# Keys' stage in another order on four engines, and w_kv, x and the first two z tiles in halves

### Which function is being tuned?

```
z = rms_norm(h, g) @ w_in                       # h: 16 meta tokens + 1024 tokens, D = 1024
u_pool, c_q, c_kv, k_rope = split(z)            # 512, 384, 256, 32
y_pool = multiscale_pool(u_pool)                # causal means over 2, 4, 8, 16, then w_pool per group
q  = rms_norm(c_q) @ w_q_b                      # 8 heads x (64 + 32)
kv = rms_norm(c_kv) @ w_kv_b                    # 8 heads x (64 keys + 64 values)
k  = [rms_norm(k_nope), rope(rms_norm(k_rope))] # per head
o  = causal_attention(q, k, v)
h  = h + concat(y_pool, o) @ w_out
h  = h + (silu(g @ w_gate) * (g @ w_up)) @ w_down   # g = rms_norm(h), D_FF = 2816
```

### What was edited?

The second half of w_kv no longer waits behind the whole of x tile 0: w_kv goes in four transfers, x tiles 0 and 1 in two each, and the pair of tiles 2 and 3 in one transfer per tile. The splits on ScalarE and VectorE follow in the same order, and TensorE runs z tiles 0 and 1 in halves over k. In the keys' stage the operations are the same, and their order on ScalarE, VectorE, GpSimd and TensorE differs.

```diff
-BLOCKS = [(0,), (1,), (2, 3), (4, 5), (6, 7, 8)]
+BLOCKS = [(0,), (1,), (2,), (3,), (4, 5), (6, 7, 8)]
+IN_HALVES = (0, 1)
...
+        X_HALVES = [(0, 0), (1, 0), (0, 1), (1, 1)]
...
+            load_w_kv(0)
             sp.dma_start(cols[:, :], io["columns"]).then_inc(cols_landed, 16)
-            sp.dma_start(w_kv[0][2][:, :, :], io["w_kv"][0]).then_inc(w_kv_landed[0], 16)
-            load_x(0)
-            sp.dma_start(w_kv[1][2][:, :, :], io["w_kv"][1]).then_inc(w_kv_landed[1], 16)
-            load_x(1)
+            load_x(0, 0)
+            load_w_kv(1)
+            load_x(1, 0)
+            load_w_kv(2)
+            load_x(0, 1)
+            load_w_kv(3)
+            load_x(1, 1)
             load_x(2)
             load_x(3)
+            load_x(4)
             load_w(T_Q)
             load_w(T_Q + 1)
-            load_x(4)
+            load_x(5)
...
@@ gpsimd @@
             key_rope(0)
+            query_heads()
             key_rope(1)
-            query_heads()
+            gain_weights()
             key_rope(2)
-            gain_weights()
             key_rope(3)
...
             key_rope(7)
-            split_lo(T_MIX)
             windows(1)
             key_rope(8)
             windows(2)
+            split_lo(T_MIX)
             windows(3)
...
@@ scalar: values(t) @@
+                if t == V_EARLY:
+                    a.wait_ge(w_used, T_POOL + 2)
...
@@ scalar @@
             key_squares(0)
             values(0)
-            query_roots()
             key_root(0)
             key_squares(1)
+            query_roots()
+            split_hi(T_POOL, block=0)
             values(1)
-            key_root(1)
-            split_hi(T_POOL, block=0)
             key_squares(2)
             split_hi(T_POOL, block=1)
+            key_root(1)
             kT_high(0)
             key_root(2)
-            values(2)
             split_hi(T_POOL, block=2)
             key_squares(3)
+            values(2)
+            values(3)
+            key_root(3)
+            kT_high(1)
+            key_squares(4)
             split_hi(T_POOL, block=3)
-            kT_high(1)
-            key_root(3)
-            values(3)
-            key_squares(4)
-            split_hi(T_POOL + 1, half=0)
+            split_hi(T_POOL + 1)
             kT_high(2)
             key_root(4)
-            split_hi(T_POOL + 1, half=1)
...
@@ vector @@
             key_sums(0)
-            d.wait_ge(root_ready, 2)
-            d.reciprocal(fac[:, QN0:N_FAC], fac[:, QN0:N_FAC]).then_inc(fac_ready, 1)
             key_norm(0)
+            key_sums(1)
+            query_inverses()
             values_low(0)
-            key_sums(1)
-            key_norm(1)
-            values_low(1)
             split_pool_lo(0)
             key_sums(2)
-            split_pool_lo(1)
+            values_low(1)
+            key_norm(1)
             kT_low(0)
             key_norm(2)
+            key_sums(3)
             values_low(2)
-            key_sums(3)
+            split_pool_lo(1)
+            values_low(3)
             kT_low(1)
             key_norm(3)
-            values_low(3)
+            split_pool_lo(2)
             key_sums(4)
...
             qT_low(1)
-            split_pool_lo(2)
             split_pool_lo(3)
-            for t in range(6, NT + 1):
-                key_sums(t)
-                kT_low(t - 2)
-                key_norm(t)
-                pool_input(t - 6)
-            kT_low(NT - 1)
-            pool_input(POOL_GROUPS - 1)
+            kT_low(4)
+            pool_input(0)
+            key_sums(6)
+            key_norm(6)
+            kT_low(5)
+            key_sums(7)
+            pool_input(1)
+            key_norm(7)
+            kT_low(6)
+            key_sums(8)
+            pool_input(2)
+            key_norm(8)
+            pool_input(3)
+            kT_low(7)
             values_low(4)
...
@@ tensor @@
-            z_tile(0)
-            z_tile(1)
+            z_half(0, 0)
+            z_half(1, 0)
+            z_half(0, 1)
+            z_half(1, 1)
             z_tile(2)
...
             key_turn(0)
+            keys(3)
             values(2)
-            keys(3)
+            values(3)
             key_turn(1)
-            values(3)
+            keys(4)
             query_turn(0)
-            keys(4)
+            keys(5)
             key_turn(2)
-            keys(5)
+            values(4)
+            keys(6)
             key_turn(3)
+            keys(7)
             query_turn(1)
             norm_row()
-            for t in range(6, NT + 1):
-                keys(t)
-                key_turn(t - 2)
-                pool_in(t - 6)
-            key_turn(NT - 1)
-            pool_in(POOL_GROUPS - 1)
-            values(4)
+            key_turn(4)
+            pool_in(0)
+            key_turn(5)
+            pool_in(1)
+            keys(8)
+            key_turn(6)
+            pool_in(2)
+            key_turn(7)
+            pool_in(3)
             values(5)
             key_turn(NT)
             values(6)
```

More of the change, by code:

```diff
@@ L134, in x_pieces @@
 def x_pieces(b):
-    if b == 0:
-        return [(slice(KT // 2 * i, KT // 2 * (i + 1)), slice(0, OWN)) for i in range(2)]
+    if b in IN_HALVES:
+        return [(slice(KT // 2 * i, KT // 2 * (i + 1)), slice(0, BLOCK_W[b])) for i in range(2)]
     return [(slice(0, KT), columns_of(t)) for t in BLOCKS[b]]
@@ L367, in build @@
         tables_landed = sem("tables_landed")
-        w_kv_landed = [sem(f"w_kv_landed{i}") for i in range(2)]
+        w_kv_landed = [sem(f"w_kv_landed{i}") for i in range(KT // 2)]
         w_k_landed = sem("w_k_landed")
         w_v_landed = sem("w_v_landed")
-        x_landed = [sem(f"x_landed{b}") for b in range(N_BLOCKS)]
+        x_landed = [[sem(f"x_landed{b}_{i}") for i in range(2 if b in IN_HALVES else 1)] for b in range(N_BLOCKS)]
         x_own_landed = sem("x_own_landed")
@@ L545, in load_x_rows, with load_x, load_w_kv @@
                   .then_inc(x_rows_landed[i], 16)
-            def load_x(b):
-                sp.dma_start(x_parts[b][2][:, :, :], io[f"x{b}"]).then_inc(x_landed[b], 16)
-            sp.dma_start(cols[:, :], io["columns"]).then_inc(cols_landed, 16)
-            sp.dma_start(w_kv[0][2][:, :, :], io["w_kv"][0]).then_inc(w_kv_landed[0], 16)
-            load_x(0)
-            sp.dma_start(w_kv[1][2][:, :, :], io["w_kv"][1]).then_inc(w_kv_landed[1], 16)
-            load_x(1)
+            def load_x(b, half=0):
+                k = x_pieces(b)[half][0] if b in IN_HALVES else slice(0, KT)
+                sp.dma_start(x_parts[b][2][:, k, :], io[f"x{b}"][:, k, :]).then_inc(x_landed[b][half], 16)
+            def load_w_kv(quarter):
+                k = slice(2 * (quarter % 2), 2 * (quarter % 2) + 2)
+                sp.dma_start(w_kv[quarter // 2][2][:, k, :], io["w_kv"][quarter // 2][:, k, :])\
+                  .then_inc(w_kv_landed[quarter], 16)
+            load_w_kv(0)
+            sp.dma_start(cols[:, :], io["columns"]).then_inc(cols_landed, 16)
+            load_x(0, 0)
[5 more added lines that the diff above has]
+            load_x(1, 1)
             load_x(2)
             load_x(3)
+            load_x(4)
             load_w(T_Q)
             load_w(T_Q + 1)
-            load_x(4)
+            load_x(5)
             sp.dma_start(w_k[2][:, :, :], io["w_kvb"][:, :, 0:HEADS * NOPE]).then_inc(w_k_landed, 16)
@@ L722, in split_hi @@
                 elif n == T_Q + 1:
-                    a.wait_ge(x_lo_ready, len(x_pieces(0)))
+                    a.wait_ge(x_lo_ready, X_HALVES.index((0, 1)) + 1)
                 elif hi_slot(n) in HI_MID:
@@ L752, in split_x, with split_x_half, split_w_kv @@
             def split_x(b):
-                a.wait_ge(x_landed[b], 16)
+                a.wait_ge(x_landed[b][0], 16)
                 for k, c in x_pieces(b):
                     a.activation(x_parts[b][0][:, k, c], x_parts[b][2][:, k, c], ACT.Copy).then_inc(x_hi_ready, 1)
[L757 to L762, removed]
+            def split_x_half(b, half):
+                k, c = x_pieces(b)[half]
+                a.wait_ge(x_landed[b][half], 16)
+                a.activation(x_parts[b][0][:, k, c], x_parts[b][2][:, k, c], ACT.Copy).then_inc(x_hi_ready, 1)
+            def split_w_kv(quarter):
+                a.wait_ge(w_kv_landed[quarter], 16)
+                if quarter == 0:
+                    a.wait_ge(cols_landed, 16)
+                hi, lo, raw = w_kv[quarter // 2]
+                for k in range(2 * quarter, 2 * quarter + 2):
+                    c = C_ATTN + k
+                    a.activation(hi[:, k % 4, :], raw[:, k % 4, :], ACT.Copy, scale=cols[:, c:c + 1])\
                         .then_inc(w_kv_hi_ready, 1)
@@ L806, in _ @@
             split_w_kv(0)
-            split_x(0)
+            split_x_half(0, 0)
             split_w_kv(1)
-            split_x(1)
+            split_x_half(1, 0)
+            split_w_kv(2)
+            split_x_half(0, 1)
+            split_w_kv(3)
+            split_x_half(1, 1)
             split_x(2)
@@ L813, in _ @@
```

(79 more changed lines are left out.)

### Where does the old version spend its time?

The page is one execution under the profiler, slowest core; times in us unless marked ns, Lnnn a source line. Parts: engine busy times, 40 slices in busy tenths (PEclk is TensorE's granted clock), DMA queues, the critical chain, the costliest instruction groups (busy, mean ns, idle before and its releaser), DMA issues.

```text
span 246.1 us, 3558 instructions; the slowest of 8 cores (244.2 to 246.1 us)
## 1 busy us (share of the span) xinstructions
PE 228.4 (93%) x1305; PEld 197.1 (80%) x1305; DVE 196.8 (80%) x294; ACT 169.5 (69%) x235; POOL 62.9 (26%) x63
## 2 busy tenths in 40 slices
PE   6299999999777989999999999899999999999994
PEld 6299999898556878779997868688888888888983
DVE  1548997689979875879997689699988969969782
ACT  2467979867885443489998498789929749577540
POOL 1000033029939386003567473000000000000000
PEclk9769999999999999999999999999999999999999
DMA  5999999818100005469607779999999999999602
GB/s 96 297 323 338 301 324 309 290 51 298 45 0 0 4 1 157 186 189 258 238 0 254 257 202 292 329 342 334 337 332 336 341 341 344 342 324 342 249 0 85
DMA packets 10001, 55.93 MB, mean 227 GB/s; under 512 B 1360, under 2 KB 1616, under 8 KB 4608
## 3 DMA queue, kind: packets, MB, share of 16 engines
q1 hardware_dynamic: 9952, 55.67, 69.3%
q0 software_dynamic: 32, 0.03, 0.1%
HBM read 55.18 MB, written 0.52 MB: 226 GB/s over the span
## 4 chain that ended last, share of the span: by engine, by line
PE 73%; DVE 12%; ACT 5%; DMA 3%; POOL 3%; issue 3%; SPq 0%; ACTq 0%
PE ps L1456 20%; PE ps L1458 19%; PE ps L1457 19%; DMA x_raw<-in_x 3%; DVE w_lo L1080 3%; PE ps L1733 3%; PE ps L1743 3%; DVE w_lo L1066 1%; PE ps L1714 1%; DVE kT_lo L1252 1%; POOL win L669 1%; PE ps L1711 1%; PE ps L1715 1%; ACT w_hi L746 1%; PE ps L1606 1%
## 5 line engine op out<-in xcount | busy, mean ns | idle before, releaser
L1080 DVE TENSOR_TENSOR w_lo<-w_raw,w_hi 128x2048 fp32r<-128x2048 f32 x32 | 73.1, 2327 | 6.9 <-ACT w_hi L746 6.9
L746 ACT ACTIVATE w_hi<-w_raw 128x2048 fp32r<-128x2048 f32 (+2 forms) x44 | 72.5, 1685 | 2.5 <-DMA w_raw<-in_w 2.5
L1456 PE MATMUL ps<-w_hi,gT_hi 128*128 128x512 f32 (+1 forms) x96 | 36.6, 381 | 1.4 <-DVE w_lo L1080 0.8
L679 POOL TENSOR_TENSOR w_lo<-w_raw,w_hi 128x2048 fp32r<-128x2048 f32 (+1 forms) x7 | 29.9, 4270 | 30.3 <-ACT w_hi L746 30.3
L1458 PE MATMUL ps<-w_hi,gT_lo 128*128 128x512 f32 (+1 forms) x96 | 35.9, 374 | 0.0
L1457 PE MATMUL ps<-w_lo,gT_hi 128*128 128x512 f32 (+1 forms) x96 | 35.8, 373 | 0.0
L1456 PEld LDWEIGHTS ps<-w_hi,gT_hi 128*128 128x128 f32 x96 | 18.1, 188 | 5.1 <-DVE w_lo L1080 1.3
L1458 PEld LDWEIGHTS ps<-w_hi,gT_lo 128*128 128x128 f32 x96 | 18.1, 188 | 3.4
L1457 PEld LDWEIGHTS ps<-w_lo,gT_hi 128*128 128x128 f32 x96 | 18.1, 189 | 3.1
L1456 PE MATMUL ps<-w_kv_hi,x_hi 128*128 128x288 f32 (+1 forms) x64 | 19.2, 300 | 0.0
L1457 PE MATMUL ps<-w_kv_lo,x_hi 128*128 128x288 f32 (+1 forms) x64 | 18.9, 295 | 0.0
(11 more groups left out here) (215 smaller groups left out, 558.8 us busy)
## 6 DMA issues: line engine op xcount, KB each, us to landing
w_raw<-in_w SPq DMA_DIRECT2D x39, 1024.0 KB, 14.9
x_rows<-in_x_rows SPq DMA_DIRECT2D x7, 512.0 KB, 8.4
w_raw<-in_w SPq DMA_DIRECT2D x3, 768.0 KB, 17.8
x_raw<-in_x SPq DMA_DIRECT2D x2, 1024.0 KB, 14.9
w_kv_raw<-in_w_kv SPq DMA_DIRECT2D x2, 576.0 KB, 8.4
x_raw<-in_x SPq DMA_DIRECT2D x1, 1104.0 KB, 22.2
x_raw<-in_x SPq DMA_DIRECT2D x1, 576.0 KB, 8.5
x_raw<-in_x SPq DMA_DIRECT2D x1, 512.0 KB, 12.0
```

The source lines that it names most:

```text
L679: pool.tensor_tensor(w_lo[s][:, 0:w], w_raw[s][:, 0:w], w_hi[hi_slot(n)][:, 0:w].bitcast(F32), ALU.subtract).then_inc(w_lo_on_pool, 1)
L746: last = a.activation(w_hi[hi_slot(n)][:, c], w_raw[s][:, c], ACT.Copy, scale=gain)
L1080: last = d.tensor_tensor(w_lo[s][:, 0:w], w_raw[s][:, 0:w], w_h[:, 0:w].bitcast(F32), ALU.subtract)
L1456: pe.matmul(out, l_h, r_h, start=first, stop=False)
```

### How fast was the old version?

| | |
|---|---|
| time, median of 3 runs | 249.11 us (248.59 to 249.59) |
| profiled execution, its own time | 248.16 us |
| its span on the slowest core | 246.1 us |
| spans of the 8 cores | 244.2 to 246.1 us |
| busy: PE, PEld | 228.4 us (93%), 197.1 us (80%) |
| busy: DVE, ACT, POOL | 196.8 us (80%), 169.5 us (69%), 62.9 us (26%) |
| moved by DMA | 55.93 MB, mean 227 GB/s |
| chain that ended last | PE 73%, DVE 12%, ACT 5%, DMA 3%, POOL 3%, issue 3% |

### What did the forecast say?

The prediction took TensorE's late start in the opening and its waits in the keys' stage (54 to 96 us) as the bounds: 249.1 - 1.8 - 1.5 = 245.8 us, between 243.6 and 248.6.

### Did it help?

Faster: a run takes 1.5% less time than it did.

| | before | after |
|---|---|---|
| time, median of the comparison | 249.35 us | 245.47 us |
| ratio of the two | | 0.985, 95% interval 0.9815 to 0.9885 |
| profiled execution, its own time | 248.16 us | 245.33 us |
| its span on the slowest core | 246.1 us | 243.6 us |
| mean granted clock, by core | 0.985 to 1.000 | 0.997 to 1.000 |

A forecast was written before the change was run, and what follows sets the result against it.

The forecast's parts named there:

- The opening starts about 2.7 us sooner and z tile 2 2.1 us sooner: Opening: first matmul near 9 us instead of 11.69; z tile 2 ready at 18.0 us, starting 2.1 us earlier.
- 1.8 us of it are kept: Opening: 1.8 us of tile 2's 2.1 us earlier start survive the full-bandwidth stream of squares' rows behind it.
- 1.5 us come from the stage: Keys' stage: reordering wins 1.5 of TensorE's 4.8 us of waits for low parts of keys and pool weights.
- Both gains carry through: Behind the keys' stage: attention and FFN are released by what precedes them, so 1.8 and 1.5 us both count.
- The strongest way to the other side: Keys' stage: delayed key norms make last turns wait about 0.5 us longer, opening gain vanishes, 251 us; slower 0.11.

### Why was the prediction right in its sum and wrong in its parts?

**The main cause.** The kernel is faster because the keys' stage waits less: with its new order alone, and the old opening, the kernel took 245.09 us beside 248.07 (0.987), as much as with the full change (0.985 and, measured again, 0.986). The new opening alone gave nothing (1.0035 of the kernel before, interval 1.001 to 1.006). The forecast was 245.8 us, as 1.8 us from the opening and 1.5 us from the stage; 245.47 was measured. Both terms were mis-sized, in opposite directions, and that the sum still fits is luck.

**"The opening starts about 2.7 us sooner and z tile 2 2.1 us sooner".** Roughly right. The first z matmul came 2.6 us sooner in the mean of the cores, tile 2 started 1.8 us and ended 1.7 us sooner. On the slowest core its x landed in time to be split at 14.8 us, and TensorE took it at 17.2 us (18.0 estimated).

**"1.8 us of it are kept".** This is the step that failed. Only 0.5 us are left at the first keys' product, and 0.07 us at the inverse roots of the row norms (53.20 and 53.13 us), from which VectorE's chain through the keys' stage starts. The kernel before kept TensorE busy for 25.97 of 26 us between 24 and 50 us; an engine that has no slack looks like the limit, but ScalarE was already waiting for transfers there (1.0 to 1.5 us for the core's own rows). Started earlier, TensorE idled up to 1.8 us in that stretch. The prediction named the full stream of transfers and still subtracted only 0.3 us for it.

On all cores of both kernels the roots come 10.2 us behind the start of ScalarE's rounding of `w_q_b`, the weights of the query heads. In the changed kernel ScalarE waited for that transfer on seven of eight cores (0.34 to 0.83 us), and the transfers were no earlier than before: the own rows landed at 35.3 us instead of 35.0, `w_q_b` at 42.9 instead of 42.7. So the opening ran up against the transfers, which the earlier start did not bring forward.

With ScalarE's square of the own rows moved behind the copies that TensorE needs, nothing was gained (51.0 us for the first keys' product, and 0.991 of the time of the kernel before). With half of the bytes left out of the rows that are loaded for the other sums of squares, `w_q_b` landed 1.6 us earlier but the roots came only 0.3 us earlier, because ScalarE's list then hung on the own rows, which still landed at 35.3 us (on seven of eight cores ScalarE took up `w_q_b` 7.0 to 7.1 us behind them). A kernel in which the own rows land earlier was not run. The roots also vary from execution to execution (means over the cores of 52.4 to 53.2 us in three traces with the old opening, 52.1 to 53.2 us in four with the new one), by more than the effect.

**"1.5 us come from the stage".** The direction and the mechanism held, and the size was too low: from its first product to the first score the stage shrank by 2.05 us (49.06 to 47.01 us) in the full change, and counted from the roots by 2.5 us (47.4 to 44.9 us); with the new order alone it is 44.9 us as well. The forecast held back because VectorE was busy 5.96 and 5.73 us of 6 where TensorE idled. That was no limit on the gain: the same VectorE work, in an order where the parts that a turn needs come first, left TensorE's waits over 0.3 us at 3.6 us in sum instead of 5.2, in spite of a new one of 1.2 us in the stage's tail. These waits account for 1.6 of the 2.05 us. Which of the four engines' lists brings the gain was not tried by itself.

**"Both gains carry through".** Right for whatever reaches the first score: from there to the last matmul both kernels took 141.4 to 141.5 us on every core.

**"The strongest way to the other side".** The fear was that the interleaved order makes the last turns wait longer and the kept start shrinks to nothing. The kept start did shrink to almost nothing. In the new order one turn did wait longer, that of the third key tile (0.6 to 1.7 us, none before), but it is not one of the last, whose 0.55 us stayed the same, and the waits ahead of the second and fourth key turns fell by more (from 1.5 to 2.2 us and 1.6 us to at most 0.4 us and none). The longer wait that cost time came with the new opening and the old order: the wait ahead of the second key turn grew from 1.5 to 2.2 us to 1.7 to 2.5 us, since the end of that wait is set by the roots and not by TensorE. After it the granted clock fell on three cores (0.78, 0.94, 0.63 and 0.80 in the four stretches from 60 to 84 us of one core), and the stage took 50.8 to 52.6 us on these. The same fall was seen on one core with the old opening and the old order, behind a wait of 1.92 us, so the new opening did not bring it about alone. Filling that wait and the one two turns later with idle matmuls held the clock at 1.00, the stage at 49.1 to 49.9 us on all cores and the time at 0.999 of the kernel before. That agrees with the Trainium skill, "TensorE: Matmul & The Clock Gate", Part 1 (the HAM clock gate), which says that "the default state is throttled, and activity releases the throttle". In the new order the waits of that stretch are 1.7 us at most, and the clock stayed at 1.00 from 54 to 84 us in every trace of it but the one from a chip on which the clock also fell in busy stretches; that the shorter waits are why is not shown.

**The slowest core.** The clock of the opening is not what the change gained by. Five of eight cores of the kernel before had a lower clock between 6 and 18 us, and none after; but with eight more warm-up matmuls, which kept all of them at full clock, the kernel before took 248.14 us beside 248.07.

### What carries over to other kernels?

When an engine is busy all through a stretch, starting it earlier pays only up to the next thing that it does not set itself; look at which other engines already wait for transfers in that stretch, and find the event from which the next stage's chain starts (here the inverse roots of VectorE), follow it back to a transfer if there is one, and measure the stage from that event: counted so, it took the same time on every core to within 0.2 us. Idle time of TensorE between dependent turns is won by order alone even where the engine that it waits for is almost full, as long as that engine has other work in its list that can wait. And measure two parts of a change apart before keeping both: here one part is all of the gain, and the other alone is not a gain.

### What did the runs show of the hardware?

- A wait of TensorE of around two microseconds in the middle of a dense stage can cost more than itself. With the new opening and the old order of the keys' stage, after waits of 1.9 to 2.5 us on three cores the granted clock fell to 0.78 to 0.82 of full speed in the stretch of 6 us around the wait, and the stage grew by 1.6 to 3.4 us over the 49.2 us of the others. Two other cores with waits of 1.9 and 2.4 us kept the clock in that stretch, so it does not follow from the length of the wait alone. In two traces with the old opening and the old order one core of 16 fell so (0.86, behind a wait of 1.92 us), and two cores with waits of 1.86 and 2.23 us kept the clock.
- At the two levels of 1.2 and 2.4 GHz the z matmuls of the opening started 0.24 and 0.133 us apart. A core that ran its first 18 of them at the low level reached the keys' stage 1.9 us after one that stayed at full clock, of which 1.1 us was its later start, and yet removing the low stretch on all cores left the kernel's time as it was (0.9996, interval 0.9965 to 1.0027).
- Eight transfers in place of four moved 270 to 294 GB/s from 6 to 12 us after the change, 292 to 326 before. The smaller pieces in the order of use brought the first matmul 2.6 us forward, at a rate about a tenth lower in these traces; that the size of the pieces is why is not shown.
